# A value projection written straight into token order, with strided stationary operands, in a one-core decoder layer

## The edit

For pairs 2 to 5 the value units now use `token_tile`. The 128 stationary columns are the tokens of one residue class, picked out of `h` with a step of 4 elements (`dilated_tokens`; 4 fp32r elements are 16 bytes). The output comes out token-major and sorted, DVE copies it to `va` in `evacuate(s)` as for pairs 0 and 1, and `vT`, the eight transposes, the two `V` banks and their copies are gone.

```diff
 def tiles_of(u):
-    if U_PAIR <= u < U_HG:
-        p, what = divmod(u - U_PAIR, 3)
-        return 4 if what == 2 and pair(p)[2] == 1 else 2
-    if U_HI <= u < U_PAIR or U_A <= u < U_UP:
+    if U_HI <= u < U_PAIR or (U_PAIR <= u < U_HG and (u - U_PAIR) % 3 == 2) or U_A <= u < U_UP:
         return 4
     return 2
...
         if u == s + 1:
-            if pair(p)[2] > 1:
-                names += [("V", p, i) for i in range(2)]
             names += [("T", p, hh, j) for hh in range(2) for j in range(score_banks(p))]
...
+            def dilated_tokens(t, d):
+
+                if d == 1:
+                    return plain_tokens(t)
+                return lambda a: a.rearrange("p (l res) -> p res l", res=d)[:, t, :]
...
                     elif n == 4:
-                        ins = token_tile(b[:, 0:256], parts, hT, plain_tokens(t))
+                        d = 1 if u < U_PAIR else pair((u - U_PAIR) // 3)[2]
+                        ins = token_tile(b[:, 0:256], parts, hT, dilated_tokens(t, d))
...
-                    if u == s + 1 and pair(p)[2] > 1:
-                        for t in range(2):
-                            evacuated(pe, ("g", s, t))
-                        for i in range(2):
-                            b = claim(pe, ("V", p, i))
-                            for n in range(4):
-                                r, t = 2 * i + n // 2, n % 2
-                                ins = transpose(b[:, n * P:(n + 1) * P], vT[:, t, r * P:(r + 1) * P])
-                            filled(ins, ("V", p, i))
...
                     if u == s + 2:
-                        if pair(p)[2] > 1:
-                            for i in range(2):
-                                evacuated(pe, ("V", p, i))
-                        else:
-                            for t in range(4):
-                                evacuated(pe, ("g", s, t))
+                        for t in range(4):
+                            evacuated(pe, ("g", s, t))
...
-                        if pair(p)[2] > 1:
-                            for i in range(2):
-                                b = ready(dve, ("V", p, i))
-                                release(dve.tensor_copy(va[:, 2 * i:2 * i + 2, :],
-                                                     b[:, :].rearrange("p (res e) -> p res e", res=2)), ("V", p, i))
...
-                    if what == 2 and d > 1:
-                        for t in range(2):
-                            b = ready(dve, ("g", u, t))
-                            release(dve.tensor_copy(vT[:, t, :].rearrange("p (res l) -> p res l", res=d),
-                                                 b[:, :].rearrange("p (l res) -> p res l", res=d)), ("g", u, t))
-                    elif what == 2:
+                    if what == 2:
                         if p:
                             ready(dve, ("O", p - 1, 1))
                         for t in range(TT):
```

More of the change, by code:

```diff
@@ L260, in layer_kernel @@
         va = at("va", 72, [P, TT, 256])
-        vT = at("vT", 114, [P, 2, S])
         prob = at("prob", 76, [P, 2, 7 * P])
```

## What the kernel has to compute

```python
ATT_GROUPS = ((128, 1), (512, 4), (2048, 16))   # window, dilation
proj = h @ w_in[l]
hq, hf, hi, hg, aq, ak, av, ga, gb = jnp.split(proj, split_idx, axis=-1)
y_b = dilated_mixture(aq, ak, av)

def dilated_group(q, k, v, slopes, window, dilation):
    def to_sub(t):   # tokens regrouped by residue class mod the dilation
        t = t.reshape(B, L, dilation, H, E).transpose(0, 2, 1, 3, 4)
        ...
    scores = jnp.einsum('bdnqhe,bdnkhe->bdnhqk', qb, kw) * (E ** -0.5)
    scores = jnp.where(valid, scores + bias, -jnp.inf)
    m = jnp.max(scores, axis=-1, keepdims=True)
    p = jnp.exp(scores - m)
    s = jnp.sum(p, axis=-1, keepdims=True)
    o = jnp.einsum('bdnhqk,bdnkhe->bdnqhe', p / s, vw)
    lse = (m + jnp.log(s))[..., 0]
```

## Baseline

| what | value |
|---|---|
| runs (us) | 1015.24, 1015.58, 1020.03 |
| profiled execution | 1020.03 us, its span 1018.3 us |
| PE busy | 956.6 us, 94% of the span |
| PEld busy | 814.4 us, 80% |
| DVE / ACT / POOL busy | 505.6 (50%) / 367.6 (36%) / 405.2 (40%) us |
| granted TensorE clock, mean | 0.98 |
| DMA queue | 110.72 MB, 33.0% of 16 engines |

### One profiled run, no edit

One profiled execution on the slowest core, in us unless ns is written; L12 is line 12 of the kernel. 1 busy time (PEld: TensorE's weight loads), 2 busy tenths in 40 slices (PEclk: granted clock), 3 DMA queues, 4 the chain that ended last, 5 costly groups with the idle time before them and its releaser, 6 DMA issues.

```text
span 1018.3 us, 12434 instructions
## 1 busy us (share of the span) xinstructions
PE 956.6 (94%) x4911; PEld 814.4 (80%) x4911; DVE 505.6 (50%) x720; ACT 367.6 (36%) x499; POOL 405.2 (40%) x163
## 2 busy tenths in 40 slices
PE   2699999999999999999999999799999999999995
PEld 2579998997888887877778799688888888888884
DVE  5955477675337888878562766522222322200006
ACT  6443332424234232335122234454434553411113
POOL 4678331313123224233333335344353354353444
PEclk9999999999999999999899999799999999999998
DMA  9623221211151858262221622122323323223212
GB/s 323 218 83 117 75 86 56 79 46 42 42 165 42 256 166 270 83 218 83 73 85 51 224 83 85 42 83 88 118 82 103 102 82 95 111 84 123 83 42 82
DMA packets 94817, 111.33 MB, mean 109 GB/s; under 512 B 1930, under 2 KB 88118, under 8 KB 94774
## 3 DMA queue, kind: packets, MB, share of 16 engines
q1 hardware_dynamic: 94774, 110.72, 33.0%
HBM read 108.62 MB, written 2.10 MB: 109 GB/s over the span
## 4 chain that ended last, share of the span: by engine, by line
PE 55%; issue 26%; DVE 10%; POOL 6%; ACT 2%; DMA 1%; SPq 0%; POOLq 0%; ACTq 0%; DVEq 0%
PE bank L931 54%; POOL w_lo L588 5%; DVE part L1281 1%; DVE x L1683 1%; DVE m_lo L1605 1%; DMA x_in<-in_x_dram 1%; DVE h_lo L1298 1%; DVE sgb L1603 1%; DVE ada L1281 1%; DVE inv L1510 0%; DVE gelu L1682 0%; PE bank L934 0%; DVE part L1292 0%; ACT m_hi L861 0%; DVE sgb L1601 0%
## 5 line engine op out<-in xcount | busy, mean ns | idle before, releaser
L588 POOL TENSOR_TENSOR w_lo<-w_raw,w_hi 128x2048 fp32r<-128x2048 f32 x73 | 337.7, 4626 | 557.5 <-ACT w_hi L656 557.5
L931 PE MATMUL bank<-h_hi,w_hi 128*128 128x512 f32 x832 | 331.9, 399 | 8.9 <-DVE h_lo L1298 6.2
L931 PE MATMUL bank<-h_lo,w_hi 128*128 128x512 f32 x832 | 328.6, 395 | 0.0
L931 PE MATMUL bank<-h_hi,w_lo 128*128 128x512 f32 x832 | 328.0, 394 | 0.0
L656 ACT ACTIVATE w_hi<-w_raw 128x2048 fp32r<-128x2048 f32 x73 | 139.4, 1909 | 234.2 <-PE bank L931 178.7
L931 PEld LDWEIGHTS bank<-h_hi,w_hi 128*128 128x128 f32 x832 | 159.4, 192 | 43.7 <-issue 8.1
L931 PEld LDWEIGHTS bank<-h_hi,w_lo 128*128 128x128 f32 x832 | 159.0, 191 | 34.0
L931 PEld LDWEIGHTS bank<-h_lo,w_hi 128*128 128x128 f32 x832 | 159.3, 192 | 32.5
L1657 DVE SCALAR_TENSOR_TENSOR conv<-bank,convc,conv 128x511 f32<-128x511 f32 x22 | 16.4, 745 | 110.8 <-ACT conv L895 110.8
L931 PE MATMUL bank<-w_hi,act_hi 128*128 128x512 f32 x176 | 68.5, 389 | 0.0
L931 PE MATMUL bank<-w_lo,act_hi 128*128 128x512 f32 x176 | 68.5, 389 | 0.0
(11 more groups left out here) (247 smaller groups left out, 1373.8 us busy)
## 6 DMA issues: line engine op xcount, KB each, us to landing
w_raw<-in_w_in_dram SPq DMA_DIRECT2D x32, 1024.0 KB, 5.2
ada<-in_w_ada_dram SPq DMA_DIRECT2D x24, 1024.0 KB, 5.3
w_raw<-in_w_up_dram SPq DMA_DIRECT2D x22, 1024.0 KB, 5.1
w_raw<-in_w_down_dram SPq DMA_DIRECT2D x11, 1024.0 KB, 4.8
w_raw<-in_w_out_dram SPq DMA_DIRECT2D x4, 1024.0 KB, 7.1
x_in<-in_x_dram SPq DMA_DIRECT2D x4, 512.0 KB, 7.1
w_raw<-in_w_in_dram SPq DMA_DIRECT2D x8, 256.0 KB, 8.5
w_raw<-in_w_branch_a_dram SPq DMA_DIRECT2D x2, 1024.0 KB, 5.0
```

The source lines that it names most:

```text
L588: pool.tensor_tensor(wlo[slot][:, :], raw[slot][:, :], whi[slot][:, :].bitcast(F32), ALU.subtract).then_inc(lo_done, 1)
L931: return pe.matmul(o, lhsT, rhs, start=start, stop=stop, **kw)
```

## Forecast, written ahead of the run

PE was taken as the bound. Per pair, 96 loads x 0.228 = 21.9 us less 11.8 removed gives +10.1; four pairs +40.4, less 1 us of waits, +39.4: 1055.0 us, range 1013 to 1067.

## Timing with the edit

New time over old: 1.0425, so slower.

The changed kernel takes 1059.76 us in the median of four runs (1059.4 to 1064.75), the kernel before 1017.02 (1015.24 to 1020.03, four runs): ratio 1.0425, 95% interval 1.039 to 1.0461, so 42.7 us slower. Forecast were 1055.0 and 39.4 us more.

What follows compares the result with a forecast made beforehand.

Steps and rivals of the forecast that it cites:

- What bounds it: PE bounds the kernel: busy 94% of the span, waiting only 3.6 us from 240 to 450 us.
- The strided load sets the pitch: Value units of pairs 2 to 5: 96 strided loads at 0.228 us, 10.1 us more per pair; chance 0.63.
- the `og` writes: ACT and DVE writes to SBUF in 16-byte steps, about 1.78 ns per element, suggesting 0.233 us per strided load.
- The short read: ACT's SBUF read of 32 elements 256 bytes apart, 242 ns: 1.44 ns per element, suggesting 0.189 us per load.
- Eight transposes, 0.88 us per pair: PE work removed in pairs 2 to 5: eight transposes taking 0.88 us, part of 11.8 us removed per pair.
- No wait before the fourth tile: Changed value units: PE's fourth tile starts 16.4 us in, so DVE's copy of the first causes no wait.
- The clock costs nothing: Changed units are load-bound, so granted clock stays 1.00 at no cost; bound if it fell, 2.6 us per pair.
- what would prove me wrong: Signs: pitch 0.120 or over 0.25, a `va` wait, clock 0.50 near value units, span growing less than PE work.
- Waits shrink by 1 us: PE's 3.6 us of waits for `w_lo` and a modulation sum gain cover from longer units; 1 us given back.
- the second: Rival: partial penalty on strided loads, 0.189 us each, four times 6.3 less 1, giving 1040 us; chance 0.08.
- Rival 1: Strided loads in the four changed units cost nothing extra: -1.1 to +2.2 us, 1014.5 to 1017.8; chance 0.19.
- rival 4: DVE releases the fourth tile late in all four changed units, 4 x 1.45 = 5.8 us, giving 1020.3; chance 0.04.

Runs made afterwards that it cites:

- The contiguous run: The changed kernel with 128 contiguous stationary tokens in pairs 2 to 5 instead of every fourth: 1026.32 us, ratio 1.0105 to the kernel before; repeated, 1024.98 us, ratio 1.0076.

## Looking back

### Why the prediction was right, and where it was off

- *What bounds it.* PE, with 3.6 us of waits in the stretch. Right: PE's busy time and the span grew by 44.0 and 44.6 us.
- *The strided load sets the pitch.* Right, and the number that the `og` writes of the earlier trace rows suggested, 1.78 ns per line, is close to the 1.82 to 1.85 measured. The reason given for carrying it over was not: I read it as a limit of the memory, and the moving read takes a new line every 0.90 ns from the same memory. That the load costs what those writes cost is not explained by any run, so the number owes something to luck. The short read of the earlier trace rows pointed the right way with too small a number.
- *The size of that pitch was off.* The sum took 0.228, between 0.223 and 0.233; measured are 0.2367 in unit 14 and 0.2333 to 0.2335 in the other three, at or above the upper of the two. That is 89.9 us in place of 87.6, so 2.4 of the gap between 39.4 and 42.7. I should have taken 1.78 ns as a price per line with the fixed part on top, 0.233, and not averaged it with a plain doubling, which no row showed. The waits below add 1.7, which makes 43.5; the 42.7 have an interval of 39.7 to 46.9. The forecast time of 1055.0 lies another 1.4 lower, since it started from the median of three runs, 1015.58, and not 1017.02.
- *Eight transposes, 0.88 us per pair.* Right, their place is empty.
- *No wait before the fourth tile.* Right, no row for `va` is among the waits.
- *The clock costs nothing.* Right in the price, wrong in the course: I expected 1.00 throughout, and a clock of 0.50 in a value unit was on my list of what would prove me wrong. It came in unit 20, behind the wait for `w_lo`. It cost nothing because the pitch of the strided loads is 0.233 us at either level, which no row had shown beforehand; the bound of 2.6 us per pair was not needed.
- *Waits shrink by 1 us.* Wrong in its mechanism, though small: they were 3.6 us and are 4.3 (2.1, 1.6 and 0.6). The longer units did not cover the wait for `w_lo`: it went from unit 24 (2.17 us at 403.77) and unit 20 (0.52 us) to unit 20 alone, with 2.10.
- *A slip of reference.* A step of exactly 4 that were free would give the sum of the first rival, free loads, and not of the second as the prediction says.
- *Rival 1, free loads at -1.1 to +2.2 us,* was mis-sized. The contiguous run cost 9.6 and 7.3 us by its two medians. Missed were the 3.94 us wait in unit 23, since I read DVE's release times from the old trace and a collision with POOL fell elsewhere in the new one, and the drop of the clock behind it. My rival 4, DVE as releaser, had the right mechanism in two units instead of four; at 0.04 it was rated too low as a companion of free loads.

### What to carry to other kernels

A layout change that moves a stride into the stationary operand must be priced by the load: with 256 moving columns there are only 8 ns of cover, with 512 some 115, so ask first which of load and matmul sets the pitch, and count the 16-byte lines that the load touches. A transposition through PE that looks wasteful (0.88 us per pair here) can be far cheaper than a strided read repeated 96 times. And a forecast for the case that "costs nothing" needs its own look at who releases the banks: slow work hides waits that fast work exposes.

### What the runs showed of the hardware that I had not expected

- A stationary read of 128 fp32r columns costs 1.81 to 1.89 ns per 16-byte line touched once that exceeds the rest (steps 3, 4, 8); step 2 is free under a matmul of 256 columns.
- That price does not follow TensorE's clock: 0.233 us per load of 128 lines at a granted clock of 1.00 and of 0.50.
- A moving read of 512 fp32r columns goes from 0.227 to 0.453, 0.462 and 0.432 us at steps 2, 4 and 8: any step tried halves it, by no count of lines.
- After a wait of 3.94 us PE ran 24 matmuls at a granted clock of 0.50, which added 2.4 us to a 3.9 us wait. Waits of 2.10, 2.11 and 2.17 us for `w_lo` were followed by a stretch at 0.50 as well; after the wait of 1.45 us in unit 8 the next start came 0.22 us later, and the ones behind it at 0.12.
